# Gathering the experts' token rows: fp32 rows against fp32r high and low parts, one product for each

## The chip, the core and the metric

The kernel runs on one core of a Trainium2 chip. The metric is the device time of one launch in microseconds (us), the median of several runs. TensorE multiplies (it loads a stationary tile, then streams a moving one past it, and adds into PSUM), VectorE and ScalarE read PSUM and write SBUF, GpSimd does little here, and the DMA queue of SyncE brings weights from HBM.

## The reference

One inference step of a two-layer encoder for 320 tokens (256 of a prompt, 64 of a running stream), D = 1024. Layer 0 pools, then a dense SwiGLU; layer 1 has windowed attention, then the part that this case is about, eight SwiGLU experts of which each token takes two:

```python
def _swiglu(h, w1, w3, w2):
    return (jax.nn.silu(h @ w1) * (h @ w3)) @ w2

def _moe(h, w_router, b_router, w1, w3, w2):
    logits = jnp.einsum('btd,de->bte', h, w_router,
                        preferred_element_type=jnp.float32) + b_router.astype(jnp.float32)
    vals, idx = lax.top_k(logits, TOP_K)
    gates = jax.nn.softmax(vals, axis=-1)
    gate_full = jnp.sum(jax.nn.one_hot(idx, N_EXPERTS, dtype=jnp.float32) * gates[..., None], axis=-2)
    y = jnp.zeros_like(h)
    for e in range(N_EXPERTS):
        y = y + gate_full[..., e:e + 1].astype(h.dtype) * _swiglu(h, w1[e], w3[e], w2[e])
    return y
```

The hidden width of an expert is 3584. All data are fp32.

## The kernel before

Everything stays on the chip in feature-major form (features on partitions, 320 tokens along the row). A precise product is made of three single-pass products of fp32r parts, high by high, high by low and low by high (`mm3`): the high part is the value rounded to the type fp32r, the low part is what is left. Weights come as units of 1 MB into six raw buffers; for each unit ScalarE rounds the high part (`hi`, into `Sh`) and VectorE subtracts to get the low part (`lo`, into `Sl`), three units deep. Semaphores and the written order of each engine's program are all that sets the order; there is no scheduler.

The experts run in one loop, an expert a turn, and each handles 128 slots, that is up to 128 tokens that chose it. An expert has 42 units: seven blocks of gate, up and down weights, in the order of `SEQ`, where the down units of a block stand after the next block's gate and up units. The last two units (down of block 6) stand alone at the end.

Which tokens sit in the slots is a one-hot matrix `Pm`, three tiles of tokens (128, 128, 64) by 128 slots, which VectorE writes from the positions `posm` (`one_hots`, line 1207). Before the loop, TensorE transposes the normed tokens to token-major rows (`rows`, line 816), ScalarE copies them from PSUM into `hrow` (lines 557 to 561), all of it while VectorE works out the routing. Then, for each expert, `gather` (line 844) forms the expert's input: for each of eight blocks of 128 features, three products add up `hrow` (stationary) times `Pm` (moving, 128 columns) over the three token tiles. They are plain fp32 products, so every one of them is two loads and two records on TensorE. `slot_info` (line 853) gets each slot's token number and gate the same way from `tg`. ScalarE rounds the gathered tile to its high part (`high_x`, line 563), VectorE subtracts it from PSUM for the low part (`low_x`, line 1216).

The gather of the next expert stands in the loop between the last transposes and the last two down units (lines 919 to 925). One more gather stands before the loop, for the first expert; the last turn gathers once more for nothing.

Of the kernel before, what the change touches and what calls it, by code (L numbers as in the profile page):

```python
# [16 lines left out]
F32 = mybir.dt.float32  # L17
# [8 lines left out]
P = 128  # L26
# [44 lines left out]
def build(nc, A):  # L71
    ctx = ExitStack()
    with ctx:
# [10 lines left out]
        Ah, Al = sb("Ah", [P, NA], F32R), sb("Al", [P, NA], F32R)  # L84
        G = sb("G", [P, FC * T])
        xT = sb("xT", [P, KC, T])
# [32 lines left out]
        posm = sb("posm", [P, 3, NE])  # L119
        tg = sb("tg", [P, 3, 2])  # L120
        si = sb("si", [P, 2])
# [4 lines left out]
        def view(t, a, n, k=None):  # L126
# [25 lines left out]

        hrow = view(G, pb0, 3 * D, 3)
        sgm, gum = view(G, 0, 1024, 2), view(G, 1024, 1024, 2)
        Pm = view(G, 2048, 384, 3)
        xgh, xgl = view(Ah, 0, KC * P, KC), view(Al, 0, KC * P, KC)
# [28 lines left out]
            "lg_done", "top_ready", "gexp_ready", "sel_ready", "pos_done", "routed"))  # L185
        hrow_done, hrow_ready = sem("hrow_done"), sem("hrow_ready")
        msilu_done, gum_ready, t_done, th_ready, tl_ready = (sem(n) for n in ("msilu_done", "gum_ready", "t_done", "th_ready", "tl_ready"))
        P_ready, gath_done, xh_ready, xl_ready, slots_done, si_ready, PT_ready = (sem(n) for n in (
            "P_ready", "gath_done", "xh_ready", "xl_ready", "slots_done", "si_ready", "PT_ready"))
        scat_done, y_added, yh_ready, yl_ready, stepped = (sem(n) for n in ("scat_done", "y_added", "yh_ready", "yl_ready", "stepped"))  # L190

# [95 lines left out]
        def _(pool):  # L287
# [6 lines left out]
                      allow_small_or_imprecise_dtypes=True).then_inc(consts, 1)  # L294
            pool.iota(tg[:, :, 0], pattern=[[P, 3]], base=0, channel_multiplier=1,
                      allow_small_or_imprecise_dtypes=True).then_inc(consts, 1)
# [20 lines left out]
            pool.memset(mask[0:64, 320:384], NEG).then_inc(consts, 1)  # L317
            for z in (lg[:, :, :], PT[:, :].bitcast(F32)):
                pool.memset(z, 0.0).then_inc(consts, 1)
# [30 lines left out]
        def _(act):  # L350
# [204 lines left out]
            nc.scalar.activation(rt[:, :, 1], rt[:, :, 0], ACT.Exp).then_inc(gexp_ready, 1)  # L555
            table(ACT.Silu)
            for n in range(6):
                act.wait_ge(hrow_done, n + 1)
                t, half = n // 2, n % 2
                r = TS if t == 2 else P  # L560
                nc.scalar.activation(hrow[0:r, t, 512 * half:512 * half + 512], PS[0:r, 2 + n % 4, :], ACT.Copy).then_inc(hrow_ready, 1)  # L561

            def high_x(hf, count):

                act.wait_ge(gath_done, count)
                nc.scalar.activation(view(Ah, 512 * hf, 512), PS[:, 1 + 3 * hf, :], ACT.Copy).then_inc(xh_ready, 1)  # L566
# [36 lines left out]
        def _(pe):  # L603
# [212 lines left out]
            def rows(n):  # L816

                t, half = n // 2, n % 2
                r = TS if t == 2 else P
                if n >= 4:  # L820
                    pe.wait_ge(hrow_ready, n - 3)
                for q in range(4):
                    last = nc.tensor.transpose(PS[0:r, 2 + n % 4, P * q:P * q + P], hT[:, 4 * half + q, P * t:P * t + r], ident[:, :])
                last.then_inc(hrow_done, 1)
# [15 lines left out]
            for n in range(3, 6):  # L840
                rows(n)
            pe.wait_ge(hrow_ready, 6)

            def gather(hf):

                for c in range(4):
                    for t in range(3):
                        r = TS if t == 2 else P
                        last = mm(PS[:, 1 + 3 * hf, P * c:P * c + P], hrow[0:r, t, 512 * hf + P * c:512 * hf + P * c + P], Pm[0:r, t, :],
                                  t == 0, t == 2)  # L850
                last.then_inc(gath_done, 1)

            def slot_info():
                for t in range(3):
                    last = mm(PS[:, 5, 0:2], Pm[:, t, :], tg[:, t, :], t == 0, t == 2)
                last.then_inc(slots_done, 1)
# [12 lines left out]
            with pe.Fori(0, m * NE + NE) as i:  # L869
# [9 lines left out]
                def up(kind, b, h):  # L879
                    n = POS[kind, b] + h  # L880
                    bank = 2 + 2 * (b % 2) + (kind == "u")
                    if kind == "g" and b == 0:
                        pe.wait_ge(xl_ready, i * 2 + (h + 1))
                    if kind == "u" and b == 1 and h == 0:
                        pe.wait_ge(si_ready, i + 1)
                    if kind == "g" and b != 1 and h == 0:
                        pe.wait_ge(gum_ready, i * NBK + (b + 1 if b == 0 else b))
                    wh, wl = unit(Q_MOE + n, 4, i * RND)
                    for k in range(4):
                        if 1 <= n < KC and k == 3:  # L890
                            scatter_next(n - 1)
                        last = mm3(PS[:, bank, :], xgh[:, 4 * h + k, :], xgl[:, 4 * h + k, :], wh[:, k, :], wl[:, k, :],
                                   h == 0 and k == 0, h == 1 and k == 3)
                    last.then_inc(unit_done, 1)
# [21 lines left out]
                for kind, b in SEQ:  # L916
# [9 lines left out]
                    for h in range(2):  # L926
                        if kind == "d":
                            down(b, h)
                        else:
                            up(kind, b, h)  # L930
            end = m * (NE * RND) + (NE - 1) * RND
            pe.wait_ge(xl_ready, m * (2 * NE) + (2 * NE + 2))
            embed(1, Q_MOE + NU, end, ORD[:4])
# [13 lines left out]
        def _(v):  # L947
# [218 lines left out]

            v.wait_ge(consts, NCONST + 4)
            v.wait_ge(lg_done, 1)
# [17 lines left out]
            link(nc.vector.tensor_tensor(eq[:, :, :], gate[:, :, :], oh[:, :, :], ALU.add))  # L1186
            nc.vector.tensor_tensor(sel[:, :, :], eq[:, :, :], valid[:, :, :], ALU.mult).then_inc(sel_ready, 1)
            v.wait_ge(gexp_ready, 1)

# [4 lines left out]
            link(nc.vector.tensor_tensor(oh[:, :, :], oh[:, :, :], column(1), ALU.mult))  # L1194
            link(nc.vector.tensor_tensor(gate[:, :, :], gate[:, :, :], oh[:, :, :], ALU.add))
            v.wait_ge(pos_done, 1)

# [9 lines left out]
            def one_hots(e, steps):  # L1207

                v.wait_ge(stepped, steps)
                for t in range(3):  # L1210
                    nc.vector.tensor_scalar(Pm[:, t, :], iota[:, 0:P], posm[:, t, bass.ds(e, 1)], None, ALU.is_equal)
                nc.vector.tensor_copy(tg[:, :, 1:2], gate[:, :, bass.ds(e, 1)]).then_inc(P_ready, 1)
                v.wait_ge(P_ready, steps)
                nc.vector.tensor_scalar(posm[:, :, bass.ds(e, 1)], posm[:, :, bass.ds(e, 1)], float(-P), None, ALU.add).then_inc(stepped, 1)

            def low_x(hf, count):
                v.wait_ge(xh_ready, count)
                low(view(Al, 512 * hf, 512), PS[:, 1 + 3 * hf, :], view(Ah, 512 * hf, 512), xl_ready)

            def take_slots(count):  # L1220
                v.wait_ge(slots_done, count)
                nc.vector.tensor_copy(si[:, :], PS[:, 5, 0:2]).then_inc(si_ready, 1)

            one_hots(0, 1)
            lo(Q_O + 6)
            low_x(0, 1)
# [118 lines left out]
```

## Time and profile before

| | |
|---|---|
| runs | 1685.53, 1685.64, 1688.51 us; median 1685.64 |
| profiled execution, first to last instruction | 1686.4 us |
| mean granted TensorE clock | 0.978 |
| TensorE matmul busy | 1611.7 us, 96% |
| VectorE busy | 1202.0 us, 71% |
| ScalarE busy | 976.6 us, 58% |
| chain that ended last, TensorE's share | 86% |

Busy time of TensorE counts records from start to modelled end, and these overlap, so a busy TensorE need not be at its peak; what a product costs is read from the distance of the starts. A granted clock of 1.00 is 2.4 GHz, 0.50 is 1.2 GHz. The experts take from about 571 to 1622 us of the span.

### The profile page before, as it was taken

What the parts mean: (1) busy time and instruction counts of PE and PEld (TensorE: products, weight loads), DVE (VectorE), ACT (ScalarE), POOL (GpSimd) and SP (SyncE); (2) the same over time, 40 slices, a digit from 0 to 9 for tenths busy, and PEclk for the clock granted to TensorE, in tenths of its full rate; (3) what the DMA queues carried; (4) which work ended last, traced back from release to release, by engine and by line L of the source; (5) the groups of instructions that cost most, each with busy time, mean ns of one, the idle gap of its engine ahead of it and who ended that gap; (6) DMA issues with size and microseconds to landing.
All of it is one profiled execution on the core that took longest, in us unless ns stands there. A gap on an engine that the chain in (4) does not pass through costs nothing.

```text
span 1686.4 us, 22887 instructions
## 1 busy us (share of the span) xinstructions
PE 1611.7 (96%) x8448; PEld 1387.4 (82%) x8448; DVE 1202.0 (71%) x1071; ACT 976.6 (58%) x890; POOL 33.4 (2%) x36
## 2 busy tenths in 40 slices
PE   2799999998999999999999999999999999999987
PEld 1799999998977788888888878878878878878876
DVE  6643334456653489789788798799788888878864
ACT  2433333354653477667667667677667667757753
POOL 5000000010000000000000000000000000000000
PEclk6899999999999799999999999999999999999999
DMA  8154444443500399799799899899989979979920
GB/s 267 29 175 150 149 150 150 150 132 101 169 26 26 134 350 373 288 348 374 282 349 378 290 341 376 299 335 371 338 283 371 377 265 368 374 261 359 377 74 32
DMA packets 207400, 423.31 MB, mean 251 GB/s; under 512 B 8016, under 2 KB 59856, under 8 KB 207360
## 3 DMA queue, kind: packets, MB, share of 16 engines
q1 hardware_dynamic: 205376, 421.93, 70.6%
q10 hardware_dynamic: 1888, 0.64, 0.2%
q8 instruction: 27, 0.44, 0.1%
q0 software_dynamic: 96, 0.18, 0.1%
q14 instruction: 13, 0.11, 0.0%
HBM read 420.77 MB, written 1.96 MB: 251 GB/s over the span
## 4 chain that ended last, share of the span: by engine, by line
PE 86%; DVE 6%; issue 4%; ACT 3%; DMA 1%; DVEq 0%; ACTq 0%; SPq 0%
PE PS L605 84%; ACT s_Sh L362 2%; PE PS L900 1%; DVE s_Sl L959 1%; DVE s_rstd L967 1%; DVE s_Al L963 1%; DVE s_xT L1236 1%; DVE s_hT L980 1%; DMA s_raw<-in_w_pool 1%; DVE s_G L1004 1%; DVE s_hT L1026 0%; PE PS L776 0%; DVE s_G L1019 0%; DVE s_hT L1024 0%; ACT s_std L379 0%
## 5 line engine op out<-in xcount | busy, mean ns | idle before, releaser
L959 DVE TENSOR_TENSOR s_Sl<-s_raw,s_Sh 128x2048 fp32r<-128x2048 f32 x395 | 904.0, 2290 | 269.7 <-ACT s_Sh L362 267.6
L362 ACT ACTIVATE s_Sh<-s_raw 128x2048 fp32r<-128x2048 f32 x399 | 764.0, 1917 | 291.4 <-PE PS L605 286.2
L605 PE MATMUL PS<-s_Sh,s_Ah 128*128 128x512 f32 x1344 | 531.0, 395 | 0.0
L605 PE MATMUL PS<-s_Sl,s_Ah 128*128 128x512 f32 x1344 | 526.2, 392 | 0.0
L605 PE MATMUL PS<-s_Sh,s_Al 128*128 128x512 f32 x1344 | 526.0, 391 | 0.0
L605 PE MATMUL PS<-s_Ah,s_Sh 128*128 128x320 f32 x1008 | 317.4, 315 | 41.8 <-DVE s_Al L963 40.8
L605 PE MATMUL PS<-s_Ah,s_Sl 128*128 128x320 f32 x1008 | 314.6, 312 | 0.0
L605 PE MATMUL PS<-s_Al,s_Sh 128*128 128x320 f32 x1008 | 314.5, 312 | 0.0
L605 PEld LDWEIGHTS PS<-s_Sh,s_Al 128*128 128x128 f32 x1344 | 253.7, 189 | 54.2
L605 PEld LDWEIGHTS PS<-s_Sh,s_Ah 128*128 128x128 f32 x1344 | 253.8, 189 | 50.2 <-DVE s_Sl L959 1.2
L605 PEld LDWEIGHTS PS<-s_Sl,s_Ah 128*128 128x128 f32 x1344 | 253.7, 189 | 48.8
L605 PEld LDWEIGHTS PS<-s_Ah,s_Sh 128*128 128x128 f32 x1008 | 192.0, 190 | 47.9 <-issue 39.0
L605 PEld LDWEIGHTS PS<-s_Al,s_Sh 128*128 128x128 f32 x1008 | 192.1, 191 | 0.2
L605 PEld LDWEIGHTS PS<-s_Ah,s_Sl 128*128 128x128 f32 x1008 | 191.9, 190 | 0.0
L963 DVE TENSOR_TENSOR s_Al<-PS,s_Ah 128x512 fp32r<-128x512 f32 (+1 forms) x82 | 54.6, 666 | 68.0 <-ACT s_Ah L566 62.7
L605 PE MATMUL PS<-s_G 64*128 64x128 f32 (+3 forms) x560 | 100.7, 319 | 1.3 <-ACT s_G L561 1.3
L605 PEld LDWEIGHTS PS<-s_G 64*128 64x128 f32 (+2 forms) x560 | 76.9, 192 | 24.6 <-issue 6.7
L584 ACT ACTIVATE s_G<-PS 128x512 f32<-128x512 f32 x56 | 33.5, 599 | 48.9 <-PE PS L605 48.9
L385 ACT ACTIVATE s_Ah<-s_hT 128x320 fp32r<-128x320 f32 x48 | 22.1, 469 | 52.2 <-DVE s_hT L1026 26.9
L409 ACT ACTIVATE s_sq<-PS 128x320 f32<-128x320 f32 x28 | 10.7, 435 | 69.5 <-PE PS L605 69.5
L566 ACT ACTIVATE s_Ah<-PS 128x512 fp32r<-128x512 f32 x18 | 10.7, 597 | 68.9 <-PE PS L605 68.9
L413 ACT ACTIVATE s_Ah<-s_G 128x640 fp32r (+1 forms) x14 | 10.2, 736 | 53.4 <-PE PS L605 47.9
(151 smaller groups left out, 756.9 us busy)
## 6 DMA issues: line engine op xcount, KB each, us to landing
s_raw<-in_w_moe SPq DMA_DIRECT2D x336, 1024.0 KB, 5.2
s_raw<-in_w_dense SPq DMA_DIRECT2D x42, 1024.0 KB, 5.0
s_raw<-in_w_ple_gate SPq DMA_DIRECT2D x8, 1024.0 KB, 5.2
s_raw<-in_w_q SPq DMA_DIRECT2D x4, 1024.0 KB, 5.0
s_raw<-in_w_o SPq DMA_DIRECT2D x4, 1024.0 KB, 5.0
s_raw<-in_w_ple_proj SPq DMA_DIRECT2D x2, 1024.0 KB, 5.1
s_xT<-in_xT SPq DMA_DIRECT2D x2, 640.0 KB, 5.4
out_yT<-s_hT SPq DMA_DIRECT2D x4, 320.0 KB, 2.4
```

Of the source, the lines that this page charges most:

```text
L362: nc.scalar.activation(Sh[:, q % NSPL, :], raw[:, q % NRAW, :], ACT.Copy).then_inc(hi_ready, 1)
L385: nc.scalar.activation(Ah3[:, c, :], hT[:, c, :], ACT.Copy).then_inc(hh_ready, 1)
L409: nc.scalar.activation(sg[:, f, :], PS[:, f, 0:T], ACT.Silu).then_inc(silu_done, 1)
L584: nc.scalar.activation(sgm[:, b % 2, :], PS[:, 2 + 2 * (b % 2), :], ACT.Silu).then_inc(msilu_done, 1)
L605: return nc.tensor.matmul(out, w, m, start=start, stop=stop, **kw)
L900: last = nc.tensor.transpose(PS[:, 0, P * q:P * q + P], gum[:, b % 2, P * q:P * q + P], ident[:, :])
L959: nc.vector.tensor_tensor(Sl[:, q % NSPL, :], raw[:, q % NRAW, :], Sh[:, q % NSPL, :].bitcast(F32), ALU.subtract).then_inc(lo_ready, 1)
L963: return nc.vector.tensor_tensor(out, x, high.bitcast(F32), ALU.subtract).then_inc(done, 1)
L967: link(nc.vector.reciprocal(rstd[:, :], std[:, :]))
L980: nc.vector.scalar_tensor_tensor(out=hT[:, c, :], in0=xT[:, c, :], scalar=vec[:, g, c:c + 1], in1=rstd[:, :], op0=ALU.mult, op1=ALU.mult). ...
L1004: nc.vector.scalar_tensor_tensor(out=hcat[:, c, o:o + b - a], in0=xT[:, c, a:b], scalar=vec[:, G_MIX0, c:c + 1], in1=rstd[:, a:b], op0=ALU ...
L1236: nc.vector.tensor_tensor(xT[:, c, :], xT[:, c, :], PS[:, bank, 0:T], ALU.add).then_inc(y_added, 1)
```

## The change

The token rows are kept as two fp32r tensors, `hrh` (ScalarE's rounded copy) and `hrl` (VectorE's difference of PSUM and `hrh`). `Pm` and `tg` become fp32r. `gather` makes two passes of single-pass products, one with `hrh` and one with `hrl`, into separate PSUM banks; the sums of the two passes are then the high and the low part of the expert's input, so `high_x` and `low_x` are both copies. `tg` has four columns: token number, high part of the gate, low part of the gate, and zero; `take_slots` adds the two gate parts. The rows lie in the place of `G` (as `GR`), partly over keys and values, so ScalarE waits until these are stored.

```diff
-        G = sb("G", [P, FC * T])
+        with nc.sbuf_tensor("s_G", [P, FC * T], F32) as G:
+            pass
+        GR = sb("GR", [P, FC * T], F32R)
...
-        hrow = view(G, pb0, 3 * D, 3)
+        hrh, hrl = view(GR, 2816, 3 * D, 3), view(GR, 2816 + 3 * D, 3 * D, 3)
         sgm, gum = view(G, 0, 1024, 2), view(G, 1024, 1024, 2)
-        Pm = view(G, 2048, 384, 3)
+        Pm = view(GR, 2048, 384, 3)
...
             table(ACT.Silu)
+            act.wait_ge(kv_stored, 80)
             for n in range(6):
...
-                nc.scalar.activation(hrow[0:r, t, 512 * half:512 * half + 512], PS[0:r, 2 + n % 4, :], ACT.Copy).then_inc(hrow_ready, 1)
+                nc.scalar.activation(hrh[0:r, t, 512 * half:512 * half + 512], PS[0:r, 2 + n % 4, :], ACT.Copy).then_inc(hrow_ready, 1)
...
-                act.wait_ge(gath_done, count)
+                act.wait_ge(gath_done, 2 * count - 1)
...
                 if n >= 4:
-                    pe.wait_ge(hrow_ready, n - 3)
+                    pe.wait_ge(hrlow_ready, n - 3)
...
-            pe.wait_ge(hrow_ready, 6)
+            pe.wait_ge(hrlow_ready, 6)

             def gather(hf):

-                for c in range(4):
-                    for t in range(3):
-                        r = TS if t == 2 else P
-                        last = mm(PS[:, 1 + 3 * hf, P * c:P * c + P], hrow[0:r, t, 512 * hf + P * c:512 * hf + P * c + P], Pm[0:r, t, :],
-                                  t == 0, t == 2)
-                last.then_inc(gath_done, 1)
+                for rows_, bank in ((hrh, 1 + 3 * hf), (hrl, 2 + hf)):
+                    for c in range(4):
+                        for t in range(3):
+                            r = TS if t == 2 else P
+                            last = mm(PS[:, bank, P * c:P * c + P], rows_[0:r, t, 512 * hf + P * c:512 * hf + P * c + P], Pm[0:r, t, :],
+                                      t == 0, t == 2)
+                    last.then_inc(gath_done, 1)

             def slot_info():
                 for t in range(3):
-                    last = mm(PS[:, 5, 0:2], Pm[:, t, :], tg[:, t, :], t == 0, t == 2)
+                    last = mm(PS[:, 5, 0:4], Pm[:, t, :], tg[:, t, :], t == 0, t == 2)
...
                     if kind == "g" and b == 0:
+                        pe.wait_ge(xh_ready, i * 2 + (h + 1))
                         pe.wait_ge(xl_ready, i * 2 + (h + 1))
...
+            def low_row(n):
+                t, half = n // 2, n % 2
+                r = TS if t == 2 else P
+                cols = slice(512 * half, 512 * half + 512)
+                v.wait_ge(hrow_ready, n + 1)
+                low(hrl[0:r, t, cols], PS[0:r, 2 + n % 4, :], hrh[0:r, t, cols], hrlow_ready)
+
+            nc.vector.tensor_copy(tg[:, :, 0:1], tok[:, :, :])
...
-                nc.vector.tensor_copy(tg[:, :, 1:2], gate[:, :, bass.ds(e, 1)]).then_inc(P_ready, 1)
+                nc.vector.tensor_copy(tg[:, :, 1:2], gate[:, :, bass.ds(e, 1)]).then_inc(tgh_ready, 1)
+                v.wait_ge(tgh_ready, steps)
+                nc.vector.tensor_tensor(tg[:, :, 2:3], gate[:, :, bass.ds(e, 1)], tg[:, :, 1:2].bitcast(F32), ALU.subtract).then_inc(P_ready, 1)
...
             def low_x(hf, count):
-                v.wait_ge(xh_ready, count)
-                low(view(Al, 512 * hf, 512), PS[:, 1 + 3 * hf, :], view(Ah, 512 * hf, 512), xl_ready)
+                v.wait_ge(gath_done, 2 * count)
+                nc.vector.tensor_copy(view(Al, 512 * hf, 512), PS[:, 2 + hf, :]).then_inc(xl_ready, 1)

             def take_slots(count):
                 v.wait_ge(slots_done, count)
-                nc.vector.tensor_copy(si[:, :], PS[:, 5, 0:2]).then_inc(si_ready, 1)
+                nc.vector.tensor_copy(sraw[:, :], PS[:, 5, 0:4]).then_inc(sraw_ready, 1)
+                v.wait_ge(sraw_ready, count)
+                nc.vector.tensor_copy(si[:, 0:1], sraw[:, 0:1])
+                nc.vector.tensor_tensor(si[:, 1:2], sraw[:, 1:2], sraw[:, 2:3], ALU.add).then_inc(si_ready, 1)
```

On TensorE, at the end of an expert, there stood before (the transposes of the last block write `PS` from `G`; `s_G` is the rows and the one-hots; an fp32 product of this list is two records in the trace, an fp32r product one):

```order
L605 MATMUL PS<-s_Sh,s_Al 128x512
L897 REGISTER_ALU
L900 MATMUL PS<-s_ident,s_G 128x128 x4
L922 REGISTER_ALU
L605 MATMUL PS<-s_G 128x128 x24
L605 MATMUL PS<-s_tg,s_G 128x2 x3
```

And now, at the same place:

```order
L611 MATMUL PS<-s_Sh,s_Al 128x512
L905 REGISTER_ALU
L908 MATMUL PS<-s_ident,s_G 128x128 x4
L930 REGISTER_ALU
L611 MATMUL PS<-s_GR 128x128 x48
L611 MATMUL PS<-s_tg,s_GR 128x4 x3
```

Nothing moved; 24 products became 48 of another type, and the three slot products changed type.

On VectorE, in the routing before the loop, from the choice of experts (`s_sel`) to the positions (`s_posm`), there stood before:

```order
L1187 TENSOR_TENSOR s_sel<-s_eq,s_valid 128x24
L1190 TENSOR_SCALAR s_rt<-s_rt 128x3
L1191 RECIPROCAL s_rt<-s_rt 128x3
L1192 TENSOR_TENSOR s_rt<-s_rt 128x3
L1193 TENSOR_TENSOR s_gate<-s_gate,s_rt 128x24
L1194 TENSOR_TENSOR s_oh<-s_oh,s_rt 128x24
L1195 TENSOR_TENSOR s_gate<-s_gate,s_oh 128x24
L1198 SCALAR_TENSOR_TENSOR s_posm<-PS,s_sel 128x24
```

And now:

```order
L1205 TENSOR_TENSOR s_sel<-s_eq,s_valid 128x24
L972 TENSOR_TENSOR s_GR<-PS,s_GR 128x512
L1209 TENSOR_SCALAR s_rt<-s_rt 128x3
L1210 RECIPROCAL s_rt<-s_rt 128x3
L1211 TENSOR_TENSOR s_rt<-s_rt 128x3
L1212 TENSOR_TENSOR s_gate<-s_gate,s_rt 128x24
L1213 TENSOR_TENSOR s_oh<-s_oh,s_rt 128x24
L1214 TENSOR_TENSOR s_gate<-s_gate,s_oh 128x24
L972 TENSOR_TENSOR s_GR<-PS,s_GR 128x512 x2
L1219 SCALAR_TENSOR_TENSOR s_posm<-PS,s_sel 128x24
```

Three of the six subtractions (`low_row`) stand inside the chain of the routing.

Also on VectorE, a little later, from the one-hots of the first expert to its slots, there stood before:

```order
L1211 TENSOR_SCALAR s_G<-s_iota,s_posm 128x128 x3
L1212 COPY s_tg<-s_gate 128x3
L1214 TENSOR_SCALAR s_posm<-s_posm 128x3
L959 TENSOR_TENSOR s_Sl<-s_raw,s_Sh 128x2048
L963 TENSOR_TENSOR s_Al<-PS,s_Ah 128x512 x2
L1222 COPY s_si<-PS 128x2
```

And now:

```order
L1232 TENSOR_SCALAR s_GR<-s_iota,s_posm 128x128 x3
L1233 CAST s_tg<-s_gate 128x3
L1235 TENSOR_TENSOR s_tg<-s_gate,s_tg 128x3
L1237 TENSOR_SCALAR s_posm<-s_posm 128x3
L972 TENSOR_TENSOR s_GR<-PS,s_GR 128x512
L972 TENSOR_TENSOR s_GR<-PS,s_GR 64x512 x2
L968 TENSOR_TENSOR s_Sl<-s_raw,s_Sh 128x2048
L1241 CAST s_Al<-PS 128x512 x2
L1245 COPY s_sraw<-PS 128x4
L1247 COPY s_si<-s_sraw 128x1
L1248 TENSOR_TENSOR s_si<-s_sraw 128x1
```

The other three subtractions stand after the one-hots and ahead of the split of a weight unit; the gather waits for all six.

## Rows read from the trace of the kernel before

**Rows 1.** The page: busy time by engine, and the chain that ended last

```profile
PE 1611.7 (96%) x8448; PEld 1387.4 (82%) x8448; DVE 1202.0 (71%) x1071; ACT 976.6 (58%) x890; POOL 33.4 (2%) x36
...
PE PS L605 84%; ACT s_Sh L362 2%; PE PS L900 1%; DVE s_Sl L959 1%; DVE s_rstd L967 1%; DVE s_Al L963 1%; DVE s_xT L1236 1%; DVE s_hT L980 1%; DMA s_raw<-in_w_pool 1%; DVE s_G L1004 1%; DVE s_hT L1026 0%; PE PS L776 0%; DVE s_G L1019 0%; DVE s_hT L1024 0%; ACT s_std L379 0%
```

**Rows 2.** The chain around one gather: start us, us, what, records

```profile
679.91 9.52 PE PS L605 x42
...
689.86 14.62 PE PS L605 x78
```

**Rows 3.** Windows: stretch, us, busy by engine (records), granted clock, DMA share, GB/s

```profile
689.70:698.05 8.35, 8.35 (x50) 6.42 (x48) 2.58 (x3) 1.19 (x2) 0.00 (x0) 1.00 0.76 281
698.05:698.74 0.69, 0.69 (x7) 0.69 (x7) 0.00 (x0) 0.58 (x2) 0.00 (x0) 1.00 0.00 0
...
555.51:570.17 14.66, 14.66 (x48) 11.07 (x48) 2.98 (x2) 2.34 (x2) 0.00 (x0) 0.51 0.60 216
571.47:576.40 4.93, 4.93 (x13) 3.87 (x14) 1.02 (x3) 0.03 (x1) 0.00 (x0) 0.50 0.00 0
...
1212.27:1220.62 8.35, 8.35 (x50) 6.42 (x48) 2.58 (x3) 1.19 (x2) 0.00 (x0) 1.00 0.75 278
1221.50:1224.90 3.40, 3.40 (x9) 2.63 (x9) 2.29 (x2) 1.63 (x1) 0.00 (x0) 0.50 0.00 0
...
1484.33:1487.74 3.41, 3.41 (x9) 2.63 (x9) 2.30 (x2) 1.62 (x1) 0.00 (x0) 0.50 0.00 0
```

**Rows 4.** Timeline of TensorE in a gather: start us, us, engine, instruction, tile, records

```profile
690.04 0.28 PE L605 MATMUL PS<-s_G 128*128 128x128 f32 x1
...
690.24 0.29 PEld L605 LDWEIGHTS PS<-s_G 64*128 64x128 f32 x2
...
690.65 0.30 PEld L605 LDWEIGHTS PS<-s_G 128*128 128x128 f32 x2
...
691.30 0.29 PEld L605 LDWEIGHTS PS<-s_G 64*128 64x128 f32 x2
```

**Rows 5.** Timeline: single-pass products of 320 columns; loads of slot products

```profile
518.77 0.31 PE L605 MATMUL PS<-s_Ah,s_Sl 128*128 128x320 f32 x1
...
519.35 0.31 PE L605 MATMUL PS<-s_Ah,s_Sh 128*128 128x320 f32 x1
...
698.38 0.41 PEld L605 LDWEIGHTS PS<-s_tg,s_G 128*128 128x128 f32 x3
```

**Rows 6.** Timeline of TensorE in attention: bf16 mask, 64-row fp32

```profile
450.67 0.34 PE L605 MATMUL PS<-s_mask,s_identb 128*128 128x384 bf16 x1
450.94 0.48 PE L605 MATMUL PS<-s_G 64*128 64x256 f32 x1
```

**Rows 7.** Timeline of TensorE's loads in the first gather, at half clock

```profile
558.93 0.93 PEld L605 LDWEIGHTS PS<-s_G 128*128 128x128 f32 x4 [0.22 <-issue]
...
560.80 0.29 PEld L605 LDWEIGHTS PS<-s_G 128*128 128x128 f32 x1 [0.22 <-issue]
```

**Rows 8.** Timeline of ScalarE, VectorE and the DMA queue: routing, stores, slots

```profile
440.66 0.58 SPq L259 DMA_DIRECT2D out_v_sample<-s_G  x1
...
551.56 0.16 DVE L1190 TENSOR_SCALAR s_rt<-s_rt 128x3 f32<-128x3 f32 x1
...
552.48 2.98 ACT L561 ACTIVATE s_G<-PS 128x512 f32<-128x512 f32 x6
...
552.69 0.18 DVE L1198 SCALAR_TENSOR_TENSOR s_posm<-PS,s_sel 128x24 f32<-128x24 f32 x1
...
554.43 0.17 DVE L1214 TENSOR_SCALAR s_posm<-s_posm 128x3 f32<-128x3 f32 x1
...
694.56 0.69 DVE L963 TENSOR_TENSOR s_Al<-PS,s_Ah 128x512 fp32r<-128x512 f32 x1 [2.98 <-ACT s_Ah L566]
...
707.39 0.16 DVE L1222 COPY s_si<-PS 128x2 f32<-128x2 f32 x1
707.61 2.29 DVE L959 TENSOR_TENSOR s_Sl<-s_raw,s_Sh 128x2048 fp32r<-128x2048 f32 x1
```

More of the change, by code:

```diff
@@ L119, in build @@
         posm = sb("posm", [P, 3, NE])
-        tg = sb("tg", [P, 3, 2])
+        tok = sb("tok", [P, 3, 1])
+        tg = sb("tg", [P, 3, 4], F32R)
+        sraw = sb("sraw", [P, 4])
         si = sb("si", [P, 2])
@@ L185, in build @@
             "lg_done", "top_ready", "gexp_ready", "sel_ready", "pos_done", "routed"))
-        hrow_done, hrow_ready = sem("hrow_done"), sem("hrow_ready")
+        hrow_done, hrow_ready, hrlow_ready = sem("hrow_done"), sem("hrow_ready"), sem("hrlow_ready")
         msilu_done, gum_ready, t_done, th_ready, tl_ready = (sem(n) for n in ("msilu_done", "gum_ready", "t_done", "th_ready", "tl_ready"))
@@ L189, in build @@
             "P_ready", "gath_done", "xh_ready", "xl_ready", "slots_done", "si_ready", "PT_ready"))
+        tgh_ready, sraw_ready = sem("tgh_ready"), sem("sraw_ready")
         scat_done, y_added, yh_ready, yl_ready, stepped = (sem(n) for n in ("scat_done", "y_added", "yh_ready", "yl_ready", "stepped"))
@@ L294, in _ @@
                       allow_small_or_imprecise_dtypes=True).then_inc(consts, 1)
-            pool.iota(tg[:, :, 0], pattern=[[P, 3]], base=0, channel_multiplier=1,
+            pool.iota(tok[:, :, 0], pattern=[[P, 3]], base=0, channel_multiplier=1,
                       allow_small_or_imprecise_dtypes=True).then_inc(consts, 1)
@@ L317, in _ @@
             pool.memset(mask[0:64, 320:384], NEG).then_inc(consts, 1)
-            for z in (lg[:, :, :], PT[:, :].bitcast(F32)):
+            for z in (lg[:, :, :], PT[:, :].bitcast(F32), tg[:, :, :].bitcast(F32)):
                 pool.memset(z, 0.0).then_inc(consts, 1)
@@ L931, in _ @@
             end = m * (NE * RND) + (NE - 1) * RND
+            pe.wait_ge(xh_ready, m * (2 * NE) + (2 * NE + 2))
             pe.wait_ge(xl_ready, m * (2 * NE) + (2 * NE + 2))
@@ L1165, in _ @@
             scaled(G_FFN1)
-            v.wait_ge(consts, NCONST + 4)
+            v.wait_ge(consts, NCONST + 5)
+            def low_row(n):
[5 more added lines that the diff above has]
+            nc.vector.tensor_copy(tg[:, :, 0:1], tok[:, :, :])
             v.wait_ge(lg_done, 1)
@@ L1187, in _ @@
             nc.vector.tensor_tensor(sel[:, :, :], eq[:, :, :], valid[:, :, :], ALU.mult).then_inc(sel_ready, 1)
+            low_row(0)
             v.wait_ge(gexp_ready, 1)
@@ L1195, in _ @@
             link(nc.vector.tensor_tensor(gate[:, :, :], gate[:, :, :], oh[:, :, :], ALU.add))
+            low_row(1)
+            low_row(2)
             v.wait_ge(pos_done, 1)
@@ L1216, in low_x @@
             def low_x(hf, count):
-                v.wait_ge(xh_ready, count)
-                low(view(Al, 512 * hf, 512), PS[:, 1 + 3 * hf, :], view(Ah, 512 * hf, 512), xl_ready)
+                v.wait_ge(gath_done, 2 * count)
+                nc.vector.tensor_copy(view(Al, 512 * hf, 512), PS[:, 2 + hf, :]).then_inc(xl_ready, 1)
             def take_slots(count):
                 v.wait_ge(slots_done, count)
-                nc.vector.tensor_copy(si[:, :], PS[:, 5, 0:2]).then_inc(si_ready, 1)
+                nc.vector.tensor_copy(sraw[:, :], PS[:, 5, 0:4]).then_inc(sraw_ready, 1)
+                v.wait_ge(sraw_ready, count)
+                nc.vector.tensor_copy(si[:, 0:1], sraw[:, 0:1])
+                nc.vector.tensor_tensor(si[:, 1:2], sraw[:, 1:2], sraw[:, 2:3], ALU.add).then_inc(si_ready, 1)
             one_hots(0, 1)
+            for n in range(3, 6):
+                low_row(n)
             lo(Q_O + 6)
```

## The prediction

> **What bounds the kernel now.** I read the page's first part and the chain that ended last [rows 1]: TensorE is busy for 96% of the span, and its matmul line alone is 84% of the chain. Then the chain inside one expert [rows 2]: 42 products without a break, four transposes, then the gather in the same unbroken chain. The gather therefore lies on the path in all eight turns of the loop; whatever it gains or loses, the span gains or loses, until another engine is late. Third, the gather itself in the windows [rows 3]: 8.35 us for the 24 products, then 0.69 us for the three slot products, 9.04 us in all. Eight of them make 72.3 us; a ninth stands before the loop and took 14.66 us, at half clock [rows 3].
>
> **What those 8.35 us are made of.** A plain fp32 product shows as two loads and two matmul records, and each block of 128 features holds six records: token tiles 0 and 1 with 128 rows, tile 2 with 64 rows. Loads begin at 690.24 (64 rows), 690.65 (128 rows) and again at 691.30 (64 rows) [rows 4], so a block takes 1.06 us, and eight make 8.4. Three pieces explain it.
> Streaming: single-pass products run at 9.52 us / 42 = 0.227 us with 512 columns [rows 2] and (519.35 - 518.77) / 4 = 0.145 us with 320 [rows 5], that is 0.42 ns a column and some 0.014 us beside. A record of the fp32 product streams 128 columns twice, 0.107 us: six are 0.64.
> Loading: three loads start within 0.41 - 0.19 = 0.22 us at the slot products, where there is next to nothing to stream [rows 5]: a load of 128 four-byte columns takes 0.11 us. Inside a tile size it hides behind the matmul before it.
> Draining: the last 128-row record starts at 690.04, its stream ends at about 690.15, yet the 64-row load starts only at 690.24 [rows 4]. At each change of the row count the engine stays empty for about 0.10 us, and then the load lies bare for 0.11. Two changes a block: 0.42 us, and 0.64 + 0.42 = 1.06. The same gap stands in attention between a bf16 mask product of 128 rows and an fp32 product of 64 rows: 0.27 us for a 384-column stream of 0.16 [rows 6]. So it goes with the row count, not with the data type.
>
> **The change part by part.**
> 1. The gather. Each part has its own pass over the eight blocks, so there are 16 blocks with three records each: 48 records, as many as now. The trace has no single-pass product with 128 columns or with 64 rows. Its cost is bounded below by the load (0.11 us a record) and above by a whole fp32 product. With the pieces above a block is: three streams of 0.053 (0.16), 0.058 more between the two 128-row tiles because a load is longer than its stream, and the same two row changes, 0.42. That is 0.64 us; times 16 it is 10.2 us against 8.35. The streaming shrinks to a quarter, but the bare loads and drains double from 16 to 32, and they were 40% of the gather. I take this value since every piece has its row: **+1.9 us** an expert. The ends are 48 x 0.11 = 5.4 us (no drains) and 2 x 8.35 = 16.7.
> A page has the drain as a rule: the Trainium skill, "TensorEngine Tiling (Array Packing)", section Key Properties, says that a change of tiling mode, not only of the tile, drains TensorE. It names no data type; by it the single-pass products drain as the fp32 ones do, and the sum stays at 10.2.
> 2. The slot products: three loads instead of six, 0.33 for 0.69 us, **-0.35 us**.
> 3. TensorE's clock. It fell to 0.50 right after two gathers, at 1221.50 and 1484.33, for 3.4 us each [rows 3], and through the whole first gather it stood at half, though TensorE was busy without a gap, and rose 4.9 us after the dense products had begun [rows 3]. In the new gather the array streams for 0.16 of 0.64 us instead of 0.64 of 1.06, less than in any stretch of the loop now. I take it that the clock falls inside each gather, after about 4 us (ends: never; at once).
> At half clock a block takes 1.87 us now [rows 7], 0.81 more than at full: 0.64 for the streams, 0.17 for loads and drains. For the new block: 0.16 more streaming, 0.05 more behind the load, 0.17: 1.02 us. So 4 us at full clock do 6.2 blocks and the other 9.8 take 10.0 us: 14.0 instead of 10.2, **+3.8**. The slots take 0.65 instead of 0.33, **+0.3**. Then dense products run at half for 3.4 to 4.9 us; about half of that is lost, 1.6 to 2.3 us; I take **+1.9**.
> An expert's sum: 1.9 - 0.35 + 3.8 + 0.3 + 1.9 = +7.5 us, times 8 = **+60**. The two falls of now cost 1.6 each already, and these 3 us come off: **+57**.
> 4. Before the loop. VectorE gets six subtractions of 0.69 us each [rows 8], in order with the routing. ScalarE's copies begin at 552.48 and the first is done at about 553.1 [rows 8]. The first subtraction waits for it, so the gate arithmetic between 551.56 and 552.69, 1.1 us, moves to 553.8 to 554.9. Two subtractions to 556.2, the positions and one-hots (552.69 to 554.60, 1.9 us) to 558.2, three more to 560.2. The gather starts 4.8 us later than 555.51. TensorE and the split of the third expert unit wait behind this. That first gather at half clock: 16 x 1.02 = 16.3 against 14.66; slots -0.65. Together **+6** (+4 to +8, with where the clock rises after it).
> 5. At no cost. ScalarE's wait for the stored keys and values: the last store is issued at 440.66 [rows 8], 110 us earlier. In the loop the low half becomes a plain copy that no longer waits for ScalarE; TensorE doesn't wait for it, with two dense units between. Taking the slots becomes three small operations: the copy ends at 707.55 and the split behind it waits for ScalarE until 707.61 [rows 8], so some 0.35 us could show in each expert (2.8 in all); where the dense units before it run at half clock it is hidden. I count 0 and keep 2.8 for the range. The second one-hot operation stands mid-expert, and VectorE is busy for only 71% of the span [rows 1].
>
> Sum: the profiled span of 1686.4 plus 57 plus 6 is 1749.4. The runs' median is 0.8 below that span, so 1748.6; I say **1749**.
>
> **The rivals.**
> A, faster: a single-pass product of 64 rows doesn't drain. Then a gather is 5.4 us, slots 0.35: -3.3 an expert, -26; before the loop 48 x 0.21 = 10.3 for 14.66, which pays for VectorE's delay: about 1659, up to 1685 if the clock falls all the same. It decides at the gap before the 64-row load: none, and the gather shrinks. For it: no row shows such a product. Against: the gap follows the row count for fp32 and bf16 alike [rows 4, 6].
> B, the clock stays up: +1.55 an expert, +12, and +6: about 1704. For it: six of eight gathers are not followed by a fall. The Trainium skill, "TensorE: Matmul & The Clock Gate", section Why this matters for your kernels, puts throughput drops in mid-kernel down to idle gaps between matmul bursts; the new gather has no long one, so by that page B holds. The trace differs: in the 8.35 us of the gather that begins at 1212.27 TensorE is busy for 8.35 us, and the clock falls behind it [rows 3].
> C, dearer records: each single-pass product costs as much as a whole fp32 product, the gather doubles to 16.7 us: +8 an expert, +64, and +6: about 1756. Nothing shows it but that the shape is new.
>
> **How the numbers follow.** Forecast 0.62, A 0.14, B 0.14, C 0.06, something else 0.04. The forecast's own ends: if the clock falls only as the gather ends, an expert costs 1.9 - 0.35 + 1.9 = +3.4, so 27 - 3 + 6 makes 1716; if it falls at once, 16.3 + 0.65 + 2.3 - 9.04 = +10.2, so 82 - 3 + 6 makes 1771. With B included the range is 1700 to 1770 and leaves out A and the rest. A measurement of this kernel can tell 0.2%, 3.4 us, from no change: slower 0.84 (forecast, B, C and half of the rest), same 0.02, faster 0.14.
>
> **What would show it.** In the trace of the changed kernel: 48 matmul records a gather, the 64-row load some 0.10 us after the stream before it, a gather of 10 us at full clock and some 14 where it falls; granted clock at 0.50 inside or after each gather; the first gather starting near 560. I am wrong if the 64-row load follows without a gap (A), if the clock stays at 1.00 across the gathers (B), or if the records stand over 0.2 us apart at full clock (C).

## The result, and the profile after

The changed kernel takes 1753.49 us (median of four runs, 1753.37 to 1754.83) against 1685.97 of before beside it: a ratio of 1.0394, 95% interval 1.0381 to 1.0407. It is slower by 67.5 us; 1749 was forecast. The page of the profile after, first part and chain, answers to [rows 1]:

```profile
span 1751.9 us, 22885 instructions
PE 1674.2 (96%) x8421; PEld 1434.7 (82%) x8421; DVE 1207.2 (69%) x1105; ACT 976.8 (56%) x890; POOL 33.5 (2%) x37
...
PE 85%; DVE 7%; issue 4%; ACT 3%; DMA 1%; DVEq 0%; SPq 0%; ACTq 0%
```

TensorE still sets the end, and its busy time has grown by 62.5 us (1611.7 before), nearly the whole of the 65.5 us between the two profiled spans. Where it grew is seen in the stretches that answer to [rows 3]: the first gather, the first in the loop, then the second one in four pieces (its gather up to the fall of the clock, the rest, the slot products, the dense products behind), and the third. Columns: stretch, length, busy time of PE, PEld, DVE, ACT, POOL, granted clock, share of the DMA engines, GB/s.

```profile
560.58:576.90 16.32, 16.32 (x48) 12.57 (x48) 2.83 (x2) 1.82 (x3) 0.00 (x0) 0.50 0.50 190
694.83:707.74 12.91, 12.91 (x51) 9.90 (x48) 2.66 (x3) 3.59 (x4) 0.00 (x0) 0.70 0.50 183
832.47:836.55 4.08, 4.08 (x24) 3.16 (x21) 1.96 (x2) 1.19 (x2) 0.00 (x0) 1.00 1.02 370
836.55:846.13 9.58, 9.58 (x30) 7.34 (x29) 0.69 (x1) 2.40 (x2) 0.00 (x0) 0.50 0.22 85
846.13:846.78 0.65, 0.65 (x4) 0.65 (x4) 0.54 (x1) 0.00 (x0) 0.00 (x0) 0.50 0.00 0
846.78:850.20 3.42, 3.42 (x9) 2.75 (x10) 2.35 (x2) 0.00 (x0) 0.00 (x0) 0.50 0.00 0
969.95:984.26 14.31, 14.31 (x51) 11.01 (x49) 2.67 (x3) 3.59 (x4) 0.00 (x0) 0.61 0.45 164
```

A whole turn, from the end of one gather to the end of the next, before and then after:

```profile
698.05:828.68 130.63, 129.84 (x603) 106.54 (x603) 110.50 (x75) 89.66 (x60) 0.00 (x0) 1.00 0.93 337
```

```profile
846.13:984.26 138.13, 137.36 (x600) 112.32 (x599) 110.61 (x78) 89.67 (x60) 0.00 (x0) 0.94 0.88 319
984.26:1122.63 138.37, 137.62 (x600) 112.39 (x599) 110.62 (x78) 89.63 (x60) 0.00 (x0) 0.94 0.88 318
```

A gather that took 8.35 us takes 12.9 to 14.3, 110.5 us in all eight instead of 66.8. The clock, 2.4 GHz as each begins, drops to 1.2 GHz 3 to 5 us into it, stays there through the slot products, and comes back 3 to 5 us into the dense products. TensorE is busy for 4.08 of 4.08 us before the drop.

The timeline of TensorE inside a gather at full clock answers to [rows 4] (start, length, engine, instruction, tile, rows*columns):

```profile
695.43 0.30 PEld L611 LDWEIGHTS PS<-s_GR 128*128 128x128 f32 x2
...
695.59 0.53 PE L611 MATMUL PS<-s_GR 128*128 128x128 f32 x2
...
695.79 0.18 PEld L611 LDWEIGHTS PS<-s_GR 64*128 64x128 f32 x1
...
696.05 0.19 PEld L611 LDWEIGHTS PS<-s_GR 128*128 128x128 f32 x1
...
696.42 0.18 PEld L611 LDWEIGHTS PS<-s_GR 64*128 64x128 f32 x1
```

From 695.43 to 696.05 one block of three single-pass products takes 0.62 us. The two 128-row loads begin 0.11 us apart; the second product begins to stream at 695.59 and, at the 0.42 ns a column worked out above, ends some 0.05 us later. The 64-row load begins only at 695.79, and the next load of 128 rows 0.26 us after that. From the start of the last product to the load with the other row count it is 0.20 us, as it was for the plain product of [rows 4] (690.04 to 690.24). So the row change holds up a single-pass product too. The gap behind the stream's end is 0.15 us here, not the 0.10 of the forecast, since the stream is shorter while the 0.20 us stay.

### The profile page after: what moved, and what is told of

It reads as the page before. It is cut to its first block, busy times and chain, and to the rows that moved or that the text cites. A ratio compares the mean times of both kernels' runs of the same rounds, so it can differ in the third digit from the quotient of the medians.

```text
span 1751.9 us, 22885 instructions
## 1 busy us (share of the span) xinstructions
PE 1674.2 (96%) x8421; PEld 1434.7 (82%) x8421; DVE 1207.2 (69%) x1105; ACT 976.8 (56%) x890; POOL 33.5 (2%) x37
## 4 chain that ended last, share of the span: by engine, by line
PE 85%; DVE 7%; issue 4%; ACT 3%; DMA 1%; DVEq 0%; SPq 0%; ACTq 0%
PE PS L611 83%; ACT s_Sh L367 2%; PE PS L908 1%; DVE s_Sl L968 1%; DVE s_rstd L976 1%; DVE s_hT L989 1%; DVE s_Al L972 1%; DVE s_xT L1264 1%; DVE s_Al L1295 1%; DMA s_raw<-in_w_pool 1%; DVE s_G L1013 0%; PE PS L782 0%; DVE s_hT L1035 0%; DVE s_G L1028 0%; DVE s_hT L1033 0%
## 5 line engine op out<-in xcount | busy, mean ns | idle before, releaser
L611 PE MATMUL PS<-s_Sh,s_Ah 128*128 128x512 f32 x1344 | 537.2, 400 | 0.0
L611 PEld LDWEIGHTS PS<-s_Sh,s_Ah 128*128 128x128 f32 x1344 | 257.5, 192 | 51.7 <-DVE s_Sl L968 1.7
L611 PE MATMUL PS<-s_GR 128*128 128x128 f32 (+1 forms) x432 | 127.5, 403 | 3.7 <-DVE s_GR L972 3.7
L611 PEld LDWEIGHTS PS<-s_GR 128*128 128x128 f32 (+1 forms) x432 | 97.8, 261 | 32.3 <-DVE s_GR L972 4.0
L1241 DVE CAST s_Al<-PS 128x512 fp32r<-128x512 f32 x18 | 12.4, 691 | 103.7 <-PE PS L611 103.7
L972 DVE TENSOR_TENSOR s_Al<-PS,s_Ah 128x512 fp32r<-128x512 f32 (+1 forms) x64 | 42.2, 659 | 5.3 <-ACT s_Ah L528 5.3
```

The lines of the kernel that those rows point to most:

```text
L611: return nc.tensor.matmul(out, w, m, start=start, stop=stop, **kw)
L972: return nc.vector.tensor_tensor(out, x, high.bitcast(F32), ALU.subtract).then_inc(done, 1)
L1241: nc.vector.tensor_copy(view(Al, 512 * hf, 512), PS[:, 2 + hf, :]).then_inc(xl_ready, 1)
```

## Experiments

**x1: the changed kernel with 128 rows everywhere.** ScalarE's copies, VectorE's subtractions and the products of tile 2 lose their limit to 64 rows:

```diff
-                r = TS if t == 2 else P
-                nc.scalar.activation(hrh[0:r, t, 512 * half:512 * half + 512], PS[0:r, 2 + n % 4, :], ACT.Copy).then_inc(hrow_ready, 1)
+                nc.scalar.activation(hrh[:, t, 512 * half:512 * half + 512], PS[:, 2 + n % 4, :], ACT.Copy).then_inc(hrow_ready, 1)
...
-                            last = mm(PS[:, bank, P * c:P * c + P], rows_[0:r, t, 512 * hf + P * c:512 * hf + P * c + P], Pm[0:r, t, :],
+                            last = mm(PS[:, bank, P * c:P * c + P], rows_[:, t, 512 * hf + P * c:512 * hf + P * c + P], Pm[:, t, :],
```

> The changed kernel with the third token tile filled up to 128 rows (rows 64 to 127 hold finite left-overs of PSUM, and their one-hot rows are zero), so that all 48 products of a gather have the same row count. If the gap of 0.10 us and the bare load of 0.11 us go with the change of the row count, a block of three products costs 3 x 0.11 = 0.33 us at full clock instead of 0.62, and a gather 5.3 us. If the clock then stays up, an expert loses 13.8 - 5.3 = 8.5 us of gather, 0.3 of slot products and about 2 of dense products at half clock: 8 x 10.9 = 87, the first gather 48 x 0.11 less (16.3 to 10.3 at half clock) = 6, and the fall near the end of the program 3.6: about 1657 us. If the clock falls all the same some 4 us after the start of a gather, 37 products are done by then and 11 take 0.21 each: a gather of 6.4 us, and 1753 - 8 x 7.4 - 6 = about 1688. Rival: the gap belongs to the turn to the next block of PSUM, not to the row count. Then a block keeps one gap of 0.21, 0.54 us, a gather is 8.6 us at full clock, and the time stays above 1700.

Measured: 1660.1 us, ratio to before 0.9841 (0.9825 to 0.9857). Stretches of x1: a gather, its slot products, the long stretch at full clock, the first gather.

```profile
816.30:821.69 5.39, 5.39 (x51) 5.39 (x50) 2.66 (x3) 2.34 (x4) 0.00 (x0) 1.00 1.04 379
821.69:822.02 0.33, 0.33 (x6) 0.33 (x5) 0.13 (x1) 0.33 (x1) 0.00 (x0) 1.00 1.05 397
576.08:1600.08 1024.00, 1015.73 (x4817) 844.14 (x4817) 888.02 (x630) 722.40 (x491) 0.00 (x0) 1.00 0.94 340
559.70:570.17 10.47, 10.47 (x50) 10.47 (x50) 2.83 (x2) 1.82 (x3) 0.00 (x0) 0.50 0.77 294
```

5.39 us for 48 products is 0.112 each: the gaps are gone, though the turns to the next block of PSUM are as many as before, so the rival falls. With the block of 0.62 us above, a row change costs single-pass products (0.62 - 0.34) / 2 = 0.14 us by this estimate. And the clock stays at 1.00 for 1024 us, through all eight gathers. The products are as thin as in the changed kernel, but without the gaps the array streams for 0.16 of 0.34 us instead of 0.16 of 0.62, and the clock holds. Of the two outcomes expected if the gaps go, it is the better one.

**x2: the same filling on the kernel before.**

```diff
-                r = TS if t == 2 else P
-                nc.scalar.activation(hrow[0:r, t, 512 * half:512 * half + 512], PS[0:r, 2 + n % 4, :], ACT.Copy).then_inc(hrow_ready, 1)
+                nc.scalar.activation(hrow[:, t, 512 * half:512 * half + 512], PS[:, 2 + n % 4, :], ACT.Copy).then_inc(hrow_ready, 1)
...
-                        last = mm(PS[:, 1 + 3 * hf, P * c:P * c + P], hrow[0:r, t, 512 * hf + P * c:512 * hf + P * c + P], Pm[0:r, t, :],
+                        last = mm(PS[:, 1 + 3 * hf, P * c:P * c + P], hrow[:, t, 512 * hf + P * c:512 * hf + P * c + P], Pm[:, t, :],
```

> The kernel before with the same filling of the third tile to 128 rows, nothing else. If the gaps go with the row count: six records a block at the 0.11 us of their loads, 0.66 instead of 1.06, a gather of 5.3 instead of 8.35 us: 8 x 3.05 = 24. The first gather, at half clock, 48 x 0.214 = 10.3 instead of 14.7, 4 us. The streams then fill 0.107 of 0.11 us, so I expect no fall of the clock after gathers, which gives back up to 3 us more: 1655 to 1658. Rival (the gap belongs to the turn to the next block of PSUM): a block of 0.66 + 0.21 = 0.87 us, a gather of 7.0 us, about 1675.

Measured: 1653.25 us, ratio 0.9793 (0.9777 to 0.9810). Stretches of x2: a gather, its slot products, the stretch at full clock.

```profile
806.55:811.91 5.36, 5.36 (x51) 5.36 (x50) 2.57 (x3) 1.20 (x2) 0.00 (x0) 1.00 1.04 382
811.91:812.60 0.69, 0.69 (x9) 0.69 (x8) 0.00 (x0) 0.49 (x1) 0.00 (x0) 1.00 0.96 362
558.90:1589.73 1030.83, 1022.85 (x4886) 851.93 (x4884) 887.43 (x607) 722.25 (x490) 0.00 (x0) 1.00 0.94 340
```

The gather fell by 2.99 us for 16 row changes, 0.19 us each for plain products. It is as long as in x1, although each plain fp32 product streams four times as much as a single-pass one (two records, each of which streams twice: the plain records of 320 columns at the program's end, shown further below, take 4.59 us for 16, 0.287 each, against 0.145 for a single-pass one): with the gaps gone both go at the 0.11 us of a load. A little more than expected came, since the clock rose at 558.90, inside the first gather.

**x6: fewer changes, same rows.** The kernel before, with the loop over token tiles outside (the first product of a bank starts its accumulation, the last one ends it):

```diff
-                for c in range(4):
-                    for t in range(3):
+                for t in range(3):
+                    for c in range(4):
...
-                                  t == 0, t == 2)
+                                  t == c == 0, t == 2 and c == 3)
```

> The kernel before with its 24 gather products in another order: per bank the four feature blocks of token tile 0, then of tile 1, then of tile 2. The products and the row counts are the same, the row count changes 4 times a gather instead of 16 times. If the change of the row count is the cost, 12 changes of 0.21 us less: 8.35 becomes 6.0 us (48 x 0.11 + 4 x 0.21 = 6.1), 2.3 less in each turn; the first gather, at half clock, loses 12 x 0.27 = 3.3. 1686 - 18 - 3 = 1665, and up to 3 less if the falls after gathers go too. Rival: a product of 64 rows is dear by itself, as often as it stands: 1686.

Measured: 1659.41 us, ratio 0.9826 (0.9809 to 0.9843). A gather of x6 and its stretch at full clock:

```profile
808.60:814.78 6.18, 6.18 (x52) 5.70 (x50) 2.72 (x3) 1.19 (x2) 0.00 (x0) 1.00 1.02 380
560.04:1597.70 1037.66, 1029.63 (x4885) 854.33 (x4884) 887.14 (x608) 722.67 (x491) 0.00 (x0) 1.00 0.94 338
```

6.18 with four changes, 5.36 with none (x2), 8.35 with sixteen: 0.18 to 0.2 us a change, with 64-row products as many as before. So it is the change that costs, not the short tile. The time is below the 1665 expected since the clock rose at 560.04, inside the first gather, which takes 7.73 us (from 556.12) instead of 14.66.

**x3 and x5: the same products and row changes, spread.** These test the clock. In x3 one block of three stands ahead of each group of three dense products of the last four down units; in x5 two of the low-part blocks stand behind the last transposes instead. In both the slot products and the copies of the gathered tile move with them, to the end of the turn. The core of x5:

```diff
+                            if b == NBK - 2:
+                                block(4 * h + 2 * f + hf)
+                            elif b == NBK - 1 and 2 <= 4 * h + 2 * f + hf:
+                                block(8 + 4 * h + 2 * f + hf)
...
                         transposes(NBK - 1)
+                        block(8)
+                        block(9)
...
-                        gather(0)
-                        gather(1)
-                        slot_info()
```

> The changed kernel with the same 48 products and the same row counts, but one block of three between every two groups of three dense products of the last four down units (high parts in the down units of block 5, low parts in those of block 6). The dense products, 0.68 us of streaming a group, keep the array busy between blocks. If it is the thin streaming of the gather that lets the clock fall, the clock stays at 1.00 through the experts, a block costs at most 0.62 us, the gather about 10 us instead of 13.8, and an expert loses 3.8 + 0.3 + 2.1 = 6.2 us: 1753 - 50 - 4 (the fall near the end) = about 1700. Up to 2 us an expert could come back where VectorE, whose copy of the low parts now stands at the end of the turn, is late with the split of the next units (1716). Rival: the clock falls for another reason (the first products of a gather as such, or a time in the turn): still 0.50 for 14 to 17 us in each turn, and 1745 or more.

Measured: 1743.76 us, runs from 1733.49 to 1752.26, ratio 1.0353 (1.0321 to 1.0385): far from the 1700, and near the rival's 1745 without its sign, a fall in each turn. The trace is that of the shortest run (1733.49); the longer ones have a lower mean clock (0.952 to 0.958 against 0.962), and no trace shows in which turns. An early turn, a late one, the stretch without a fall, and what TensorE waited for in it (total, times, longest):

```profile
713.65:847.22 133.57, 131.59 (x600) 107.49 (x599) 111.02 (x78) 89.53 (x60) 0.00 (x0) 1.00 0.91 330
1252.28:1388.76 136.48, 134.47 (x600) 109.67 (x599) 110.99 (x79) 89.54 (x60) 0.00 (x0) 0.97 0.89 323
583.52:1105.76 522.24, 514.15 (x2342) 420.35 (x2342) 434.19 (x303) 352.65 (x236) 0.00 (x0) 1.00 0.92 331
...
PE PS L611 <- DVE s_Al L974: 5.9, 4, 1.5
```

For 522 us, over three spread gathers and the first half of a fourth, the clock stays at 1.00. But in each of these turns TensorE now stands 1.5 us waiting for the low part of the last transposed tile, a wait that the gather used to cover; and the first later fall, at 1105.76, comes 2 us after such a wait (1102.21 to 1103.69 in that turn). The three turns before had the same wait and no fall. That left open whether the blocks or the hole took the clock. x5 puts two blocks into the hole, where they cover most of the wait.

> The spread kernel x3 once more, with two of the low-part blocks set behind the last four transposes again, where TensorE waited up to 1.5 us in each turn of x3 for VectorE's low part of the transposed tile (the gather had covered that wait). If the thin gather is what takes the clock, and that hole took it again in the later turns of x3, the clock now stays at 1.00 through all eight turns. A turn is then 130.63 + 16 x 0.638 + 0.33 - 9.04 = 132.1 us (x3 at full clock 133.55, the changed kernel 138.3), and the time about 1753 - 8 x 6.1 - 2 = 1702. Rival: in the later turns of x3 the blocks themselves let the clock fall, not the hole; then it falls in them again and the time is 1720 to 1740.

Measured: 1705.5 us, ratio 1.0096 (1.0077 to 1.0115). A turn and the stretch at full clock:

```profile
710.82:843.14 132.32, 131.38 (x600) 107.49 (x599) 110.92 (x78) 89.55 (x60) 0.00 (x0) 1.00 0.93 333
580.72:1645.68 1064.96, 1055.64 (x4823) 863.99 (x4821) 889.90 (x630) 721.42 (x491) 0.00 (x0) 1.00 0.91 327
```

No fall in eight turns; what is left of the wait is at most 0.4 us a turn. The same 51 products with the same row changes cost 132.32 - 130.63 = 1.7 us a turn more than before when the clock holds, and 7.5 and 7.7 more in the turns of the changed kernel, where it doesn't. The clock is thus worth about 48 us of the 67.5 (1753.49 - 1705.5), the records, the routing and the end the rest; this is an estimate, since x5 also stands otherwise in the turn and before itself measured 1685.97 beside the one and 1687.21 beside the other. That spreading the blocks keeps the clock is shown; that the hole took it in x3 is likely, but no run has the hole without the blocks. The Trainium skill, "TensorE: Matmul & The Clock Gate", section Why this matters for your kernels, blames idle gaps between matmul bursts. In x3 one of 1.5 us does stand ahead of the fall (and, without a fall, in the three turns before it); in the changed kernel there is none and the clock falls all the same.

**x4: VectorE's subtractions behind the routing.** `low_row` of 0 to 2 moved from inside the gate arithmetic to behind `one_hots`, where 3 to 5 stood.

> The changed kernel with VectorE's six subtractions for the low token rows moved behind the routing's positions and one-hots, where three of the six stood before. If VectorE's order sets the start of the first gather, the wait for ScalarE's first copy and the first three subtractions no longer delay the routing: one-hots at about 555, six subtractions of 0.69 us, a start at about 559 instead of 560.6, and the time 1.5 us less (1752). Rival: TensorE's last transposes or ScalarE's copies set it: the start stays at 560.6.

Measured: 1750.13 us, a single run. VectorE in the changed kernel, then in x4: the first gate operation and the first subtractions.

```profile
551.53 0.18 DVE L1202 TENSOR_TENSOR s_gate<-s_iota,s_rt 128x24 f32<-128x24 f32 x1
...
553.70 0.69 DVE L972 TENSOR_TENSOR s_GR<-PS,s_GR 128x512 fp32r<-128x512 f32 x1 [1.45 <-ACT s_GR L567]
```

```profile
550.25 0.18 DVE L1202 TENSOR_TENSOR s_gate<-s_iota,s_rt 128x24 f32<-128x24 f32 x1
...
554.04 3.14 DVE L972 TENSOR_TENSOR s_GR<-PS,s_GR 128x512 fp32r<-128x512 f32 x5
```

The 1.45 us wait for ScalarE is gone. From the first gate operation to the gather it was 9.05 us (551.53 to 560.58) and is 7.84 (to 558.09 in x4): 1.2 us of the 1.5 expected. So these 1.2 us of the start are VectorE's order. Of the 3.4 us by which this one run is shorter, 1.3 more lie ahead of the routing (550.25 against 551.53), where nothing was changed.

**x7: the slot part alone, on x2.** One-hots, slot table and gate parts of the change, the token rows left plain fp32:

```diff
-        Pm = view(G, 2048, 384, 3)
+        Pm = view(GR, 2048, 384, 3)
...
-                        last = mm(PS[:, 1 + 3 * hf, P * c:P * c + P], hrow[:, t, 512 * hf + P * c:512 * hf + P * c + P], Pm[:, t, :],
+                        last = mm(PS[:, 1 + 3 * hf, P * c:P * c + P], hrow[:, t, 512 * hf + P * c:512 * hf + P * c + P], Pm[:, t, :].bitcast(F32),
...
-                    last = mm(PS[:, 5, 0:2], Pm[:, t, :], tg[:, t, :], t == 0, t == 2)
+                    last = mm(PS[:, 5, 0:4], Pm[:, t, :], tg[:, t, :], t == 0, t == 2)
```

> The faster kernel x2 (before, third token tile filled to 128 rows) with the slot part of the change alone: one-hots and the slot table as fp32r, the gate as two parts, three single-pass slot products instead of three plain fp32 ones, and three small operations on VectorE to take the slots. If the slot products are worth their three loads, 0.35 us a turn: 127.53 becomes 127.2 us and the time 2.8 less (1650). Between x1 and x2 the turn differed by 0.24, which would be 1.9 (1651). Rival: VectorE's small operations show in the split behind them and eat it: 1653 as x2.

Measured: 1649.43 us, ratio 0.9764 (0.9746 to 0.9782), the fastest here. A turn of x2, then one of x7:

```profile
684.37:811.91 127.54, 126.72 (x605) 105.41 (x604) 110.48 (x75) 89.64 (x60) 0.00 (x0) 1.00 0.95 346
```

```profile
683.67:811.00 127.33, 126.58 (x602) 105.12 (x601) 110.67 (x78) 89.65 (x60) 0.00 (x0) 1.00 0.95 346
```

A turn is 0.2 us shorter, not 0.35; eight make 1.7 of the 3.8 us between the medians. The rest lies outside the turns; part of it is that near the end of the program the clock stands at half for 6.8 us in x7 (from 1589.67) and for 10.2 in x2 (from 1589.73). The runs of the two overlap (1647.31 to 1650.24, 1649.84 to 1653.41), so the turn shows the gain better than the medians.

## Why the prediction was right, point by point

| step | forecast | measured |
|---|---|---|
| block at full clock, at half | 0.64, 1.02 us | 0.62, 1.02 us |
| a gather in the loop | 14.0 us | 12.9 to 14.3, mean 13.8 |
| slot products at half clock | 0.65 us | 0.65 us |
| an expert (before 130.63) | +7.5 us | +7.5, +7.7 |
| before the loop | +6 us | +6.1 us |
| the eight turns | +57 us | +55.5 us |
| end of the program | 0 | +3.8 us |
| median of the runs against the profiled span | -0.8 us | +1.6 us |

**The gather (step 1) and rival A.** The drain and the bare load stand before single-pass products as before plain ones, and x1, x2 and x6 show, by two ways of removing them, that they go with the row change, at 0.18 to 0.2 us each for plain products and some 0.14 for single-pass ones. That it is not the data type is shown by x1 and x2, one type in each; in [rows 6] row count and type change together. The split of the 0.21 us was off: the gap is 0.15 us, not 0.10, which leaves some 0.05 for the bare load, not 0.11 (0.62 - 0.16 of streams - 0.06 between the 128-row tiles - 2 x 0.15, halved). The two errors cancel in the block, so its 0.64 was in part luck. Rival A fell at the point that the prediction named. C fell too, but neither by its time nor by its sign: its 1756 is nearer to the 1753.49 measured than the forecast is, and records over 0.2 us apart are what the forecast expects as well (0.64 / 3 = 0.21; measured 0.62 / 3 = 0.21). What speaks against C is that a block at full clock takes 0.62 us and not the 1.06 of a block of plain products.

**The clock (step 3) and rival B.** The clock fell inside every gather, 5.2, 4.1 and 3.1 us after the start of the first three, for the 4 us taken; the rows above show both levels. That it would fall was argued from the streams; the 4 us were a choice between ends that gave 1716 and 1771, and that they came out is luck. B's time, 1704, is close to what x5 measures with the clock kept up by other means (1705.5): the rival's price was right, its condition was not. The prediction laid the fall to how little the array streams in such a gather. x1 bears this out as far as it goes: it keeps the same thin products, takes away the gaps, and the clock holds. Every fall in a gather of the changed kernel came within 5.2 us of its start, and x1's gathers last 5.39 us, so that they are shorter is unlikely to be the reason; no run keeps the length without the gaps. But taking the gaps away also raises the share of the time in which the array streams, from 0.16 of 0.62 us to 0.16 of 0.34; whether the gaps as such or this share decides is not shown.

**Before the loop (step 4).** The first gather starts at 560.58 instead of 555.51 and takes 16.32 instead of 14.66; the slot products take 0.66 for 1.30: 5.07 + 1.66 - 0.65 = 6.1. Of the 5.07, 0.6 lies ahead of the routing (the first gate operation starts at 551.53, before at 550.92), where runs differ by as much without the change (x4: 550.25, with the same program up to there). x4 shows VectorE's part in the rest.

**What cost nothing (step 5).** TensorE waits for none of these in the loop's gathers, and in x5, with the clock up, a turn's 1.7 us over before stands against 1.55 forecast; so the three small operations may show some 0.15 us a turn, and x7's missing 0.15 fits that; it was not tried by itself.

**What was missed.** The end of the program, counted at nothing. The chain of before, then of after, at the last statistics products, each with the window of these products (columns as above):

```profile
1627.95 0.57 PE PS L605 x2
...
1631.76 4.59 PE PS L605 x16
```

```profile
1631.76:1636.35 4.59, 4.59 (x18) 3.32 (x19) 0.00 (x0) 0.51 (x2) 0.00 (x0) 1.00 0.00 0
```

```profile
1689.57 4.28 PE PS L611 x12
...
1694.41 7.40 PE PS L611 x16
```

```profile
1694.41:1701.81 7.40, 7.40 (x18) 4.96 (x19) 0.00 (x0) 0.47 (x1) 0.00 (x0) 0.61 0.00 0
```

These products start 62.65 us later than before, of which 1.0 arose in the scatter products just ahead (4.84 us from 1689.57 on, 3.81 from 1627.95 on), and they take 2.8 us longer: the clock stood at 0.50 from 1689.88 to 1700.12 and not at all in this stretch of before. So the loop cost 62.65 - 1.0 - 6.1 = 55.5 us instead of 57, and the end gave 3.8 on top; two small errors partly cancel. The interval at half clock near the end stands in the traces of all seven experiments too (6.8 us from 1600.08 in x1), with and without thin gathers; why before escaped it stays open.

The step from span to runs was missed too. The prediction took the median 0.8 us below the profiled span, as it was for before; the changed kernel's median is 1.6 us above its span of 1751.9. Its profiled run took 1753.6 us, 1.7 more than its span, and in the seven experiments a run is longer than its span by as much. So the profiled execution of before, with a span of 1686.4, was by this estimate some 2 us longer than the median of its runs. Of the 4.9 us between 1748.6 and 1753.49 this step is one half, and the terms above the other (0.1 - 1.5 + 3.8).

## What to carry to other kernels

Count a change of the row count between TensorE products as an instruction of its own, and remove it (fill the tile, here with rows that meet zeros in the one-hots, or order the loop by tile) before thinking of cheaper passes: a fill of two lines took 33 us off here, where thinner streams behind the same loads gained nothing (5.39 us in x1, 5.36 in x2). Before putting short, gappy products into a stretch, price the half clock in them and in the dense work behind; it was about 48 of 67 us here. And before moving work, see what waits it covers: x3 uncovered one of 1.5 us in each turn, and lost its clock in some turns, which x5, with the wait covered again, did not.

## What the runs showed of the hardware that was not expected

Thin products alone don't cost the clock: x1 streams 128 columns single-pass at a pitch of 0.11 us for 5.4 us in each turn and the clock stays at 1.00 for 1024 us, while the same products at 0.21 us a record lose it. In the first gather, where the clock stands at half, it was back 3.5 us after the start under plain fp32 products without gaps (x2: gather from 555.40, clock up at 558.90), and 3.9 us after it with four row changes left (x6: from 556.12, up at 560.04); under the single-pass ones of x1 it was not back in 10.5 us, though they follow one another as closely (48 in 10.47 us).
